# RMSNorm tiles issued one ahead, constant loads on two queues, and the rotary tables computed later and partly on GpSimd

### What is the reference?

```python
mod = silu(c) @ ada_w + ada_b                      # six vectors of 1024
sh_m, sc_m, gt_m, sh_f, sc_f, gt_f = split(mod, 6)
h = rmsnorm(x, norm_mix_g) * (1 + sc_m) + sh_m     # first norm
q, k, v, g_ret, b, c_cv, u, g_a, g_b = split(h @ w_in)
q, k = rope(q, cos, sin), rope(k, cos, sin) * d**-0.5   # ang = positions * inv_freq
y_a = (silu(g_ret) * head_layernorm(retention(q, k, v))) @ ret_w_out
y_b = (b * conv3(c_cv * u)) @ conv_w_out
x = x + gt_m * ((sigmoid(g_a) * y_a + sigmoid(g_b) * y_b) @ mix_w_out)
h = rmsnorm(x, norm_ffn_g) * (1 + sc_f) + sh_f     # second norm
x = x + gt_f * ((silu(h @ w_gate) * (h @ w_up)) @ w_down)
return rmsnorm(x, final_norm_g)
```

### What was edited?

`norm_tile` is split into `norm_A` (square sum, scale, power, scaled copy) and `norm_B` (transposes and evictions), and both norm loops issue `norm_A` of tile t+1 ahead of `norm_B` of tile t. The eleven constant transfers alternate between the SP and the ACT queue. The block that computes the rotary tables moves from before the first norm loop to behind it, and seven kinds of its steps move from VectorE to GpSimd; in program order the first weight loads of the retention stage, which GpSimd also issues, come behind that block.

```diff
         def cdma(out_ap, in_ap):
-            ADD("sp", lambda e: e.dma_start(out=out_ap, in_=in_ap), writes=[Bconst], dma_key="const")
+            q = "sp" if cdma_n[0] % 2 == 0 else "act"
+            cdma_n[0] += 1
+            ADD(q, lambda e: e.dma_start(out=out_ap, in_=in_ap), writes=[Bconst], dma_key="const")
...
-        ADD("dve", lambda e: e.tensor_tensor(out=ang, ...
-        for (dst, shift) in ((sinT, 0.5), (cosT, 0.75)):
-            (six "dve" operations and the Sin activation)
-        ADD("dve", lambda e: e.tensor_scalar(out=nsinT, in0=sinT, ...
         ADD("dve", lambda e: e.memset(Rb[:, :, :], 0.0), writes=[Bcols])
...
-        def norm_tile(t, src_ap, src_bufs, xn_ap, xn_buf, Acol, Bcol, ABbuf):
+        def norm_A(t, src_ap, src_bufs, xn_ap, xn_buf):
             ADD("dve", lambda e: e.scalar_tensor_tensor(out=xn_ap, ..., accum_out=c_ss[:, t:t + 1]),
                 reads=src_bufs, writes=[xn_buf, Bss[t]])
...
             ADD("act", lambda e: e.activation(out=xn_ap, in_=src_ap, func=AF.Identity, scale=c_rs[:, t:t + 1]),
                 reads=src_bufs + [Bss[t]], writes=[xn_buf])
+
+        def norm_B(t, xn_ap, xn_buf, Acol, Bcol, ABbuf):
             par = tp_par[0]
             tp_par[0] ^= 1
             banks = (0, 1) if par == 0 else (2, 3)
...
+        def p0_A(t):
+            s_ = t % 4
+            xs_ap = E[:, s_ * 1024:(s_ + 1) * 1024]
+            ADD("sp", lambda e, xs_ap=xs_ap, t=t: e.dma_start(out=xs_ap, in_=x_d[t * P:(t + 1) * P, :]),
+                writes=[Bxs[s_]], dma_key="xs%d" % s_)
+            norm_A(t, xs_ap, [Bxs[s_]], E[:, (4 + t % 2) * 1024:(5 + t % 2) * 1024], Bxn[t % 2])
+
+        p0_A(0)
         for t in range(NT):
-            norm_tile(t, xs_ap, [Bxs[s]], xn_ap, Bxn[t % 2], c_A1, c_B1, BAB1)
+            if t + 1 < NT:
+                p0_A(t + 1)
+            norm_B(t, E[:, (4 + t % 2) * 1024:(5 + t % 2) * 1024], Bxn[t % 2], c_A1, c_B1, BAB1)
+        ADD("pool", lambda e: e.tensor_tensor(out=ang, in0=c_posf..., in1=invf..., op=ALU.mult),
+            reads=[Bcols, Bconst], writes=[Brope])
+        for (dst, shift) in ((sinT, 0.5), (cosT, 0.75)):
+            ADD("pool", lambda e, shift=shift: e.tensor_scalar(out=uu, in0=ang, scalar1=float(1.0 / TWO_PI), scalar2=shift,
+                                                               op0=ALU.mult, op1=ALU.add), reads=[Brope], writes=[Brope])
+            ADD("dve", lambda e: e.tensor_copy(out=ki, in_=uu), reads=[Brope], writes=[Brope])
+            ADD("dve", lambda e: e.tensor_tensor(out=ff, in0=uu, in1=ki, op=ALU.subtract), reads=[Brope], writes=[Brope])
+            ADD("pool", lambda e: e.tensor_scalar(out=uu, in0=ff, scalar1=0.0, scalar2=None, op0=ALU.is_lt),
+                reads=[Brope], writes=[Brope])
+            ADD("pool", lambda e: e.tensor_tensor(out=ff, in0=ff, in1=uu, op=ALU.add), reads=[Brope], writes=[Brope])
+            ADD("pool", lambda e: e.tensor_scalar(out=ff, in0=ff, scalar1=1.0, scalar2=0.0, op0=ALU.min, op1=ALU.max),
+                reads=[Brope], writes=[Brope])
+            ADD("act", lambda e, dst=dst: e.activation(out=dst, in_=ff, func=AF.Sin, bias=float(-np.pi), scale=float(TWO_PI)),
+                reads=[Brope, Bcols], writes=[Brope])
+        ADD("pool", lambda e: e.tensor_scalar(out=nsinT, in0=sinT, scalar1=-1.0, scalar2=None, op0=ALU.mult),
+            reads=[Brope], writes=[Brope])
...
         load_gu(0)
+        norm_A(0, x1[:, 0, :], [Bx1[0]], xn2[0], Bxn2[0])
         for t in range(NT):
-            norm_tile(t, x1[:, t, :], [Bx1[t]], xn2[t % 2], Bxn2[t % 2], c_A2, c_B2, BAB2)
+            if t + 1 < NT:
+                norm_A(t + 1, x1[:, t + 1, :], [Bx1[t + 1]], xn2[(t + 1) % 2], Bxn2[(t + 1) % 2])
+            norm_B(t, xn2[t % 2], Bxn2[t % 2], c_A2, c_B2, BAB2)
```

More of the change, by code:

```diff
@@ L299, in build_nc @@
         ADD = S.add
+        cdma_n = [0]
         def cdma(out_ap, in_ap):
-            ADD("sp", lambda e: e.dma_start(out=out_ap, in_=in_ap), writes=[Bconst], dma_key="const")
+            q = "sp" if cdma_n[0] % 2 == 0 else "act"
+            cdma_n[0] += 1
+            ADD(q, lambda e: e.dma_start(out=out_ap, in_=in_ap), writes=[Bconst], dma_key="const")
         cdma(c_ccol, ccol_d[:, :])
@@ L345, in build_nc @@
         invf = p1[:, 0:64]
-        ADD("dve", lambda e: e.tensor_tensor(out=ang, in0=c_posf.unsqueeze(2).broadcast_to([P, NT, 64]),
-                                             in1=invf.unsqueeze(1).broadcast_to([P, NT, 64]), op=ALU.mult),
-            reads=[Bcols, Bconst], writes=[Brope])
-        for (dst, shift) in ((sinT, 0.5), (cosT, 0.75)):
[L350 to L362, removed]
         ADD("dve", lambda e: e.memset(Rb[:, :, :], 0.0), writes=[Bcols])
@@ L428, in build_nc @@
         Bxn = [Buf("xn%d" % i) for i in range(2)]
-        for t in range(NT):
[L430 to L434, removed]
-            norm_tile(t, xs_ap, [Bxs[s]], xn_ap, Bxn[t % 2], c_A1, c_B1, BAB1)
+        def p0_A(t):
[4 more added lines that the diff above has]
+            norm_A(t, xs_ap, [Bxs[s_]], E[:, (4 + t % 2) * 1024:(5 + t % 2) * 1024], Bxn[t % 2])
@@ new lines, in build_nc @@
+        p0_A(0)
+        for t in range(NT):
+            if t + 1 < NT:
+                p0_A(t + 1)
+            norm_B(t, E[:, (4 + t % 2) * 1024:(5 + t % 2) * 1024], Bxn[t % 2], c_A1, c_B1, BAB1)
+            if t == 1:
+                pass
+        ADD("pool", lambda e: e.tensor_tensor(out=ang, in0=c_posf.unsqueeze(2).broadcast_to([P, NT, 64]),
+                                              in1=invf.unsqueeze(1).broadcast_to([P, NT, 64]), op=ALU.mult),
+            reads=[Bcols, Bconst], writes=[Brope])
```

### Where does the old version spend its time?

The page is one execution under the profiler, slowest core; times in us unless marked ns, Lnnn a source line. Parts: engine busy times, 40 slices in busy tenths (PEclk is TensorE's granted clock), DMA queues, the critical chain, the costliest instruction groups (busy, mean ns, idle before and its releaser), DMA issues.

```text
span 1717.9 us, 25536 instructions; the slowest of 8 cores (1710.3 to 1717.9 us)
## 1 busy us (share of the span) xinstructions
PE 1301.3 (76%) x7640; PEld 728.4 (42%) x7640; DVE 719.1 (42%) x1806; ACT 407.7 (24%) x1054; POOL 497.1 (29%) x878
## 2 busy tenths in 40 slices
PE   0222788888888888789999595224999999999932
PEld 0122566666666666534444232122444444444410
DVE  0433355555555555512112132233134444334477
ACT  0233244444444343411111000234111111110100
POOL 0001356565656565621211154001300202011011
PEclk9999999999999999989999788555999999999976
DMA  8121502112022020322210566400520403020022
GB/s 163 37 74 39 85 2 44 21 25 44 2 45 44 2 44 1 87 58 41 48 27 1 87 160 138 81 1 25 147 49 1 99 0 86 1 74 13 1 87 109
DMA packets 18563, 89.88 MB, mean 52 GB/s; under 512 B 3200, under 2 KB 3328, under 8 KB 13824
## 3 DMA queue, kind: packets, MB, share of 16 engines
q0 software_dynamic: 6336, 49.29, 16.7%
q1 hardware_dynamic: 12096, 38.97, 6.7%
HBM read 129.14 MB, written 8.39 MB: 80 GB/s over the span
## 4 chain that ended last, share of the span: by engine, by line
PE 70%; DVE 8%; DMA 8%; ACT 5%; issue 5%; POOL 3%; SPq 0%; DVEq 0%; POOLq 0%; ACTq 0%
PE ps L524 13%; PE ps L620 10%; PE ps L871 9%; PE ps L875 9%; PE ps L892 9%; PE ps L409 4%; PE ps L722 3%; PE ps L726 3%; PE ps L734 3%; PE ps L730 3%; ACT E L559 3%; DVE hT L421 2%; DMA U<-x 2%; DMA U<-maskT 2%; DMA ring<-mix_l 2%
## 5 line engine op out<-in xcount | busy, mean ns | idle before, releaser
L524 PE MATMUL ps<-ring,hT 128*128 128x256 bf16 x2048 | 245.8, 273 | 9.0 <-DMA ring<-w_l 7.5
L524 PEld LDWEIGHTS ps<-ring,hT 128*128 128x128 bf16 x2048 | 192.0, 98 | 36.0 <-issue 9.7
L892 PE MATMUL ps<-U,E 128*128 128x512 bf16 x704 | 162.2, 390 | 40.5 <-DVE BC L895 40.5
L620 PE MATMUL ps<-hT,ring 128*128 128x512 bf16 x768 | 186.6, 379 | 1.3 <-DMA ring<-wc_l 1.3
L871 PE MATMUL ps<-hT,ring 128*128 128x512 bf16 x704 | 167.4, 381 | 0.0
L875 PE MATMUL ps<-hT,ring 128*128 128x512 bf16 x704 | 166.3, 379 | 0.0
L880 DVE TENSOR_TENSOR E<-ps,U 128x512 bf16<-128x512 f32 x88 | 60.8, 691 | 242.3 <-PE ps L875 238.9
L545 POOL TENSOR_TENSOR E<-E 128x256 bf16<-128x256 f32 x128 | 92.8, 725 | 179.7 <-DVE E L569 79.7
L839 POOL TENSOR_TENSOR U<-U 128x1024 bf16<-128x1024 f32 x22 | 51.5, 2347 | 316.5 <-PE ps L892 284.4
L895 DVE TENSOR_TENSOR BC<-ps,BC 128x512 f32<-128x512 f32 x192 | 130.3, 690 | 28.5 <-PE ps L892 18.9
L878 ACT ACTIVATE U<-ps 128x512 f32<-128x512 f32 x88 | 52.5, 597 | 373.4 <-PE ps L871 373.4
(11 more groups left out here) (110 smaller groups left out, 1951.6 us busy)
## 6 DMA issues: line engine op xcount, KB each, us to landing
ring<-adaw_l POOLq DMA_DIRECT2D x12, 1024.0 KB, 16.3
U<-ffn_w_down SPq DMA_DIRECT2D x22, 512.0 KB, 4.0
E<-x SPq DMA_DIRECT2D x16, 512.0 KB, 3.5
ring<-w_l POOLq DMA_DIRECT2D x8, 1024.0 KB, 11.3
ring<-wp_l POOLq DMA_DIRECT2D x8, 1024.0 KB, 9.1
U<-x SPq DMA_DIRECT2D x16, 512.0 KB, 3.9
ring<-wgu_l POOLq DMA_DIRECT2D x4, 2048.0 KB, 15.8
out<-BC SPq DMA_DIRECT2D x16, 512.0 KB, 2.7
```

Source lines behind the costliest of these rows:

```text
L524: ADD("pe", lambda e, kc=kc, half=half: e.matmul(PS[half][:, 0:256], lhsT=hT[:, kc, t * P:(t + 1) * P], rhs=W[:, kc, half * 256:(half + 1) ...
L620: ADD("pe", lambda e, j=j, bank=bank, kc=kc: e.matmul(PS[bank][:, :], lhsT=W[:, kc, j * P:(j + 1) * P], rhs=hT[:, kc, tb * 512:(tb + 1) * ...
L892: ADD("pe", lambda e, ci=ci, bank=bank, t=t, hs=hs: e.matmul(PS[bank][:, :], lhsT=actT[b][:, ci, t * P:(t + 1) * P], rhs=Wdb[b][:, ci, hs] ...
```

### How fast was the old version?

| what | value |
|---|---|
| time before, median of 2 runs | 1719.82 us (1718.77 to 1720.87) |
| profiled execution, its own time | 1719.52 us |
| span of its slowest core (core 6) | 1717.9 us |
| spans of the 8 cores | 1710.3 to 1717.9 us |
| mean granted TensorE clock of the cores | 0.928 to 0.932 |
| busy share PE / DVE / ACT / POOL | 76% / 42% / 24% / 29% |
| chain that ended last, PE / DVE / DMA / ACT | 70% / 8% / 8% / 5% |
| matmuls of the norm transposes (L409) | 256, 62.0 us busy, 162.4 us idle before them |

### What did the forecast say?

The prediction took one tile's chain, running alone with no engine full, to bound both norm loops. Its terms, 96 us (loops) + 16 (front) - 28 (tables), gave 84 us gained: 1636 us, range 1614 to 1660 us.

### Did it help?

The edit saved 5.5% of the run time.

The changed kernel takes 1626.35 us (median) against 1720.55 us for the kernel before in the same runs; the ratio is 0.9448, with a 95% interval of 0.9425 to 0.9470. The predicted 1636 us lies 10 us above that, and the time is inside the stated range. Some runs fell into a slower state of the chip: the ratios and their intervals leave these out, the medians include them, and so a difference of two medians can be off by about 1 us.

What follows compares the result with a forecast made beforehand.

Steps and rivals of the forecast that it cites:

- The loops are bound by one tile's chain: Both norm loops: two tiles share a 6.9 us pass, about 3.5 us a tile, 3.8 allowed; 96 us gained.
- The allowance for ScalarE and VectorE: Norm loops: 3.8 us a tile allowed in place of about 3.5 us, for the two engines' own work.
- The 3.2 us of work a tile: Norm loops: ScalarE and VectorE each have about 3.2 us of work per tile, estimated from the profile page's groups.
- The front becomes 16 us shorter: Before the first loop: the tables leave VectorE, which ran them from 39.84 to 56.67 us; about 16 us gained.
- The tables come back exposed: Behind the first loop: GpSimd's table steps take 24 us past the last eviction, lost load overlap 4 us; 28 us lost.
- GpSimd's single-operand steps are somewhat cheaper than an addition: Table block on GpSimd: single-operand steps cost somewhat less than a 1024-column addition near 2.35 us.
- nine GpSimd steps in the block: Table block behind the first loop: nine serial GpSimd steps and seven or so hand-overs, estimated at 24 us.
- Splitting the constant transfers is worth nothing: Constant transfers at the front: two queues gain nothing, since the last constant waits for bytes, not for its issue.
- The forecast way to slower: Table block takes 80 us with 8 us GpSimd steps, tiles still take 6 us: some 1740 us; chance of slower 0.01.

### Why was the prediction nearly right?

The main cause of the measured gain is that the two norm loops work on two tiles at a time. With the loops issued one tile ahead and nothing else changed, the kernel took 1613.99 us against 1719.97 us, 106 us less; the whole change gave 94.2 us, since moving the rotary tables alone cost 12.6 us (1732.59 us).

- *The loops are bound by one tile's chain, not by an engine; two tiles will share it, at 3.5 us a tile, with 3.8 us allowed: 96 us for both loops.* The mechanism is right, and this is the term that was mis-sized. A pass of the chain stayed at 7.0 to 7.1 us and carried two tiles, 3.5 us each; the loops went from 113.0 to 60.3 us and from 111.7 to 58.4 us, 106 us in all. The allowance for ScalarE and VectorE was not needed: with the first loop issued two tiles ahead it ran at 2.84 us a tile, so neither engine was the limit at 3.5 us. The 3.2 us of work a tile that the prediction gave them was too much: VectorE does a tile without a pause in 2.73 us, while the durations of its operations add up to 3.1 us; neighbouring operations of one engine overlap a little in the records. The sum also has a slip: from 6.9 to 3.8 us a tile is 3.1 us, not 3.2, so by its own figures the loops were worth 93 us; the 3.2 us fit the loop's mean pass of 7.0 us. The 10 us missing here are nearly the whole error of the forecast; the other terms were off by about 1 us each.
- *The front becomes 16 us shorter.* It became 14.9 us shorter: the first square sum started at 45.86 us in place of 60.78 us. The missing microsecond is that of the last constant, which landed at 38.0 us in place of 36.8 us.
- *The tables come back exposed, 24 us of them and 4 us of lost overlap for the weight loads: 28 us lost.* Measured: 28.7 us, from 10.96 to 39.67 us between the last eviction and the first convolution matmul. Some 23.7 us of it are the table block (106.11 to about 129.8 us); the rest is the overlap of the loads with the last tile. The place of the loads in GpSimd's list was worth nearly half of the 28.7 us: with the loads ahead of the tables the kernel took 1612.22 us, 12 to 14 us less than the change.
- *GpSimd's single-operand steps are somewhat cheaper than an addition.* This held for four of the seven, 1.05 us against 2.34 us; the two comparisons and the negation took 2.78 us each. The prediction also counted nine GpSimd steps in the block: there are ten, and eight of them lie behind the last eviction. These errors cancelled, so that the block's 24 us came out is partly luck. The Trainium skill's page "GPSIMD Engine Reference", section "4.1 Engine selection", gives GpSimd about half of VectorE's speed with two inputs and roughly line rate with one. The trace agrees on the addition (2.34 us on GpSimd, 1.22 us on VectorE before), and not on the comparison, which took 2.78 us where VectorE had taken 0.69 us.
- *Splitting the constant transfers is worth nothing.* With all of them on one queue again the kernel took 1625.46 us, the same within the intervals, and the last constant landed 2 us earlier (36.0 us) though it was issued 4.7 us later. The Trainium skill says so in "DMA: Bandwidth & Descriptors", section "Issuing engines are not separate DMA queues": transfers run on the same engines whichever engine issues them. The trace agrees: a second issuing engine did not land the last constant sooner (38.0 us). That the constant waits for its bytes, the prediction's reason, fits these times but was not tested by itself.

The forecast way to slower, GpSimd steps of 8 us and tiles of 6 us, did not come about: no table step on GpSimd took over 2.80 us and a tile took 3.5 us.

### What carries over to other kernels?

Where the chain of waits walks round a loop through three or four engines and each of them is idle for half the time or more, the limit can be the order in which an engine's list holds the next iteration's first step: divide one pass of the chain by the iterations in flight, and take the larger of that and the busiest engine's measured pace. Here two tiles in flight gave half a pass (3.5 us) exactly; with three, a third of a pass would have been 2.35 us, VectorE's own pace was 2.73 us, and the loop took 2.84 us, slightly more than the larger of the two. Work that is moved to where an engine seems idle must be followed down that engine's list: here the weight loads behind the tables waited for them, and issuing the loads first gave 12 to 14 us back. A change with several parts should be timed part by part; this one was better without the move of the tables (1613.99 against 1626.35 us).

### What did the runs show of the hardware that was not expected?

- GpSimd's `tensor_scalar` on 1024 fp32 columns has no single price: 1.05 us for multiply and add or for min and max, 2.78 us for a lone multiplication or a lone comparison, 1.05 us for that multiplication with a neutral addition, and 3.64 us for the comparison with a neutral multiplication.
- The transposes of the norm loops do not follow the granted clock in the records: eight took 1.95 us in the first loop of the kernel before, at a granted clock of 1.00 (2.4 GHz), and 1.95 us in its second loop at 0.50 (1.2 GHz), where TensorE had waited 16 and 10 us for weight blocks just before. In the first loop of the changed kernel four cores had a granted clock of 1.00 and four of 0.57 to 0.60, and the 128 transposes kept TensorE busy for 30.3 to 30.8 us on all eight.
